# Loading the tiles of a weight ring two at a time

## The edit

The ring keeps its 10 places, now laid out as 5 pairs of neighbours. Tiles at even and odd neighbouring positions of the ring's order are loaded with one transfer of 2 MB where both are plain tiles (39 pairs, 78 tiles); the host lays their rows beside each other in a new input `w_two`. A pair has one semaphore count, so both of its tiles count as loaded together, and it is issued at the place of its first tile, after both old tiles are released. The eight indexer tiles, the indexer-key tile, one key tile beside them and the last gate tile of the ring stay single.

```diff
+PAIRABLE = ("k", "q", "v", "out", "query", "gate")
+TWO = [(a, b) for a, b in zip(IN_RING[0::2], IN_RING[1::2]) if a[0] in PAIRABLE and b[0] in PAIRABLE]
+PARTNER = {a: b for a, b in TWO}
+FIRST = {b: a for a, b in TWO}
+LOADED = {}
+_loads = [0] * RING
+for _n, _tile in enumerate(IN_RING):
+    if _tile in FIRST:
+        LOADED[_tile] = LOADED[FIRST[_tile]]
+    else:
+        _loads[_n % RING] += 16
+        LOADED[_tile] = (_n % RING, _loads[_n % RING])
...
-    ring = sb("ring", [P, RING, SLOT])
+    ring = sb("ring", [P, RING // 2, 2 * SLOT])
...
+    def ring_tile(tile, width=D):
+
+        n = RING_POS[tile]
+        at = D if tile in FIRST else 0 if tile in PARTNER else n % 2 * SLOT
+        return ring[:, n % RING // 2, at:at + width]
...
-                n = RING_POS[kind, k]
-                if n >= RING:
-
-                    before = IN_RING[n - RING]
-                    if before[0] in ("k", "ki"):
-                        turn = TURN[INDEX_KEYS if before[0] == "ki" else before[1]]
-                        sp.wait_ge(lo_ready, PARTS * (turn + 1))
-                    else:
-                        sp.wait_ge(tile_used, used(before))
-                sp.dma_start(ring[:, n % RING, 0:width.get(kind, D)], d["w_" + kind][k]).then_inc(tile_loaded[n % RING], 16)
+                if (kind, k) in FIRST:
+                    continue
+                n, pair = RING_POS[kind, k], (kind, k) in PARTNER
+                for m in range(n, n + 1 + pair):
+                    if m >= RING:
+                        before = IN_RING[m - RING]
+                        released(before)
+                        if before in PARTNER:
+                            released(PARTNER[before])
+                        if before in FIRST and not pair:
+                            released(FIRST[before])
+                if pair:
+                    sp.dma_start(ring_tile((kind, k), 2 * D), d["w_two"][TWO.index(((kind, k), PARTNER[kind, k]))]).then_inc(tile_loaded[n % RING], 16)
+                else:
+                    wide = width.get(kind, D)
+                    sp.dma_start(ring_tile((kind, k), wide), d["w_" + kind][k]).then_inc(tile_loaded[n % RING], 16)
...
-                n = RING_POS[kind, k]
-                pe.wait_ge(tile_loaded[n % RING], 16 * (n // RING + 1))
-                return ring[:, n % RING, :]
+                slot, count = LOADED[kind, k]
+                pe.wait_ge(tile_loaded[slot], count)
+                return ring_tile((kind, k), 2 * IW if kind == "idx" else D)
```

More of the change, by code:

```diff
@@ L340, in _, with released @@
                     ("k", 13): (("subk", SUBK[:, :, :]), ("ple", PLET[:, :, :]))}
+            def released(before):
+                if before[0] in ("k", "ki"):
+                    turn = TURN[INDEX_KEYS if before[0] == "ki" else before[1]]
+                    sp.wait_ge(lo_ready, PARTS * (turn + 1))
+                else:
+                    sp.wait_ge(tile_used, used(before))
             width = {"idx": 2 * IW, "ki": KC * IDIM}
@@ L403, in _ @@
                     n = split_width(h)
-                    w = ring[:, RING_POS[split_tile(h)] % RING, n * u:n * (u + 1)]
+                    w = ring_tile(split_tile(h))[:, n * u:n * (u + 1)]
                     nc.gpsimd.tensor_tensor(WL[:, u, 0:n], w, WH[:, u, 0:n].bitcast(F32), ALU.subtract).then_inc(lo_ready, 1)
@@ L429, in high_parts @@
             def high_parts(h):
-                n, wide = RING_POS[split_tile(h)], split_width(h)
-                act.wait_ge(tile_loaded[n % RING], 16 * (n // RING + 1))
+                wide, (slot, count) = split_width(h), LOADED[split_tile(h)]
+                act.wait_ge(tile_loaded[slot], count)
                 for u in range(PARTS):
@@ L435, in high_parts @@
                         act.wait_ge(part_used, PARTS * (TURN[h] - 1) + u + 1)
-                    nc.scalar.activation(WH[:, u, 0:wide], ring[:, n % RING, wide * u:wide * (u + 1)], ACT.Copy).then_inc(hi_ready, 1)
+                    nc.scalar.activation(WH[:, u, 0:wide], ring_tile(split_tile(h))[:, wide * u:wide * (u + 1)], ACT.Copy).then_inc(hi_ready, 1)
             act.wait_ge(loaded["xq"], 16)
@@ L1271 @@
     }
+    shared["w_two"] = np.stack([np.concatenate([shared["w_" + kind][k] for kind, k in two], axis=1) for two in TWO])
     keys = np.arange(T)
```

## The program it belongs to

```python
h = x
hn = rms_norm(h, norm_mix[i])
proj = hn @ w_in[i]
qa, ka, va, qb, kb, vb, qi, ki, wi = jnp.split(proj, offs, axis=-1)
...
out_a = chunked_relpos_attention(qa, ka, va, rel_bias[i])
...
out_b = dsa_attention(qb, kb, vb, qi, ki, wi)
h = h + jnp.concatenate([out_a, out_b], axis=-1) @ w_out[i]
h = h + peer_ffn(rms_norm(h, norm_ffn[i]), peer_query[i], peer_sub_keys[i], peer_u[i], peer_v[i])
gate = jax.nn.sigmoid(rms_norm(h, norm_ple[i]) @ ple_gate[i])
h = h + gate * (p[i] @ ple_proj[i])
```

## Baseline

| what | value |
|---|---|
| time before, median of 3 runs | 555.26 us (555.26 to 556.84) |
| the profiled execution's own time | 555.66 us |
| its span on the slowest core, number 6 | 554.1 us (cores: 548.0 to 554.1) |
| PE busy | 336.7 us (61%) |
| GpSimd busy | 150.6 us (27%) |
| data moved by this core | 182.76 MB, mean 330 GB/s |
| packets of the queue that carries the weights | 16674, 115.01 MB |
| packets of the queue that carries the gathers | 4608, 67.11 MB |
| median time from issue to landing, key and query-weight tiles | 24.6 us and 29.0 us |

### Profiler output for the unedited kernel

The page is one execution under the profiler, slowest core; times in us unless marked ns, Lnnn a source line. Parts: engine busy times, 40 slices in busy tenths (PEclk is TensorE's granted clock), DMA queues, the critical chain, the costliest instruction groups (busy, mean ns, idle before and its releaser), DMA issues.

```text
span 554.1 us, 7184 instructions; the slowest of 8 cores (548.0 to 554.1 us)
## 1 busy us (share of the span) xinstructions
PE 336.7 (61%) x2620; PEld 199.7 (36%) x2620; DVE 187.4 (34%) x337; ACT 93.0 (17%) x217; POOL 150.6 (27%) x117
## 2 busy tenths in 40 slices
PE   2899998899999998966555003322232233323387
PEld 2778767785898875812002000000000000000031
DVE  0910521341252863100000763335433443443311
ACT  2532325342242312100011001000000000000001
POOL 0883665642154630000000121133221221320000
PEclk9799999998999999986575555555555555555567
DMA  8999999999979999999999999999999999999994
GB/s 221 355 337 342 335 343 310 337 335 349 343 229 334 339 344 341 346 326 329 342 345 343 343 348 335 315 344 341 338 344 338 348 350 344 344 347 345 334 342 163
DMA packets 21604, 182.76 MB, mean 330 GB/s; under 512 B 2673, under 2 KB 3217, under 8 KB 3649
## 3 DMA queue, kind: packets, MB, share of 16 engines
q1 hardware_dynamic: 16674, 115.01, 61.4%
q0 software_dynamic: 4608, 67.11, 35.3%
q10 hardware_dynamic: 288, 0.18, 0.2%
HBM read 182.03 MB, written 0.26 MB: 329 GB/s over the span
## 4 chain that ended last, share of the span: by engine, by line
DMA 51%; PE 34%; DVE 6%; issue 4%; ACT 2%; POOL 1%; SPq 0%; ACTq 0%; DVEq 0%; POOLq 0%
DMA later<-in_uv,expert_index 30%; DMA ring<-in_w_query 10%; DMA ring<-in_w_k 9%; PE bank L900 6%; PE bank L1017 6%; PE bank L962 4%; PE bank L966 4%; PE bank L963 4%; DVE later L864 3%; PE bank L1044 3%; PE bank L1181 2%; DMA gains<-in_gains 2%; PE bank L932 1%; PE bank L922 1%; POOL w_lo L405 1%
## 5 line engine op out<-in xcount | busy, mean ns | idle before, releaser
L405 POOL TENSOR_TENSOR w_lo<-ring,w_hi 128x512 fp32r<-128x512 f32 (+1 forms) x68 | 90.3, 1350 | 76.5 <-ACT w_hi L436 75.7
L1181 PE MATMUL bank<-later,work 128*32 128x512 f32 x160 | 38.7, 1057 | 112.7 <-DVE work L867 112.7
L900 PE MATMUL bank<-ring,own_t 128*32 128x512 f32 x416 | 62.9, 726 | 20.8 <-DMA ring<-in_w_query 15.2
L382 POOL DMA_INDIRECT later<-in_uv,expert_index x20 | 29.7, 1487 | 158.5 <-PE bank L1181 93.6
L962 PE MATMUL bank<-x_hi,w_hi 128*128 128x256 f32 x256 | 68.0, 296 | 6.1 <-ACT w_hi L436 6.1
L864 DVE SCALAR_TENSOR_TENSOR later<-later,work 128x2048 f32<-128x2048 f32 x20 | 45.9, 2296 | 63.0 <-DMA later<-in_uv,expert_index 63.0
L963 PE MATMUL bank<-x_lo,w_hi 128*128 128x256 f32 x256 | 66.4, 290 | 0.0
L1181 PEld LDWEIGHTS bank<-later,work 128*32 128x32 f32 x160 | 4.6, 140 | 145.4 <-issue 145.4
L962 PEld LDWEIGHTS bank<-x_hi,w_hi 128*128 128x128 f32 x256 | 51.1, 200 | 9.1 <-issue 9.1
L1181 PE MATMUL bank<-stage,work 128*32 128x512 f32 x96 | 23.2, 1057 | 49.6 <-DVE work L867 49.6
L436 ACT ACTIVATE w_hi<-ring 128x512 fp32r<-128x512 f32 (+1 forms) x68 | 38.9, 612 | 86.3 <-DMA ring<-in_w_k 55.4
(11 more groups left out here) (196 smaller groups left out, 332.9 us busy)
## 6 DMA issues: line engine op xcount, KB each, us to landing
ring<-in_w_k SPq DMA_DIRECT2D x16, 1024.0 KB, 24.6
ring<-in_w_q SPq DMA_DIRECT2D x16, 1024.0 KB, 24.2
ring<-in_w_query SPq DMA_DIRECT2D x16, 1024.0 KB, 29.0
ring<-in_w_v SPq DMA_DIRECT2D x12, 1024.0 KB, 22.4
ring<-in_w_out SPq DMA_DIRECT2D x11, 1024.0 KB, 19.3
ring<-in_w_gate SPq DMA_DIRECT2D x9, 1024.0 KB, 28.6
ring<-in_w_idx SPq DMA_DIRECT2D x8, 1040.0 KB, 27.0
later<-in_w_v SPq DMA_DIRECT2D x3, 1024.0 KB, 17.0
```

What stands on the lines that cost most here:

```text
L382: nc.gpsimd.indirect_dma_start(PICKED[pick_slot(n)], None, d["uv"], bass.IndirectOffsetOnAxis(ap=IDX[:, n:n + 1], axis=0)).then_inc(picked ...
L405: nc.gpsimd.tensor_tensor(WL[:, u, 0:n], w, WH[:, u, 0:n].bitcast(F32), ALU.subtract).then_inc(lo_ready, 1)
L900: ins = mm(blocks(bank, b), lhsT, w[:, BW * b:BW * (b + 1)], start=first, stop=last)
L1181: ins = mm(blocks(PEERBANK, b), DG[:, g, :], PICKED[pick_slot(g)][:, D + BW * b:D + BW * (b + 1)], start=g == 0, stop=g == PICKS - 1)
```

## Measured

The kernel now needs 0.88% more time.

The changed kernel takes 561.23 us (median of 5 runs, 559.52 to 561.85) against 555.98 us before (5 runs): a ratio of 1.0088, with a 95% interval of 1.0069 to 1.0106. It is about 5 us slower. The profiled execution has a span of 560.3 us on core 7, its slowest.

The account below looks back on a forecast made before the run. DMA was taken to bound the kernel nearly everywhere, its end following from bytes plus the queues' dry time. The sum was 555.3 + 3.1 - 1.4 = 557.0 us, range 552.5 to 561.5 us.

Parts of the forecast that it names:

- the sum: Whole kernel: 555.3 us plus 3.1 for the late landing minus 1.4 for larger packets, giving 557.0 us.
- The place and the way: At 150 to 166 us: late key tile 9 delays key tile 11's split through PE; dry time grows from 3.4 us.
- The landing: Key tile 9, ring position 28, counts as landed only with key tile 10: another 1.05 MB at 342 GB/s, 3.1 us.
- The step that failed: PE to about 160 us: key tile 11's split comes 3.1 us later, dry time grows from 3.4 to about 6.5 us.
- The gain from larger packets: Weight loads of all 39 pairs, 82 MB: 344 GB/s instead of 342 would save 1.4 us.
- eight tiles in flight keep the queues full elsewhere: Outside the dry stretch at 150 to 166 us: eight tiles instead of nine in flight keep the queues full; no cost.
- the last pair of expert-query tiles costs nothing: Before the routing: PE pays one more tile, 1.97 us, counted as nothing with nine gate tiles, 28 us, in flight.

## Review

### Why the prediction was right, and too small

The main cause is one pair of the 39. Key tile 9 is needed as soon as it lands, and as half of a pair with key tile 10 it counts as landed only when both have. With that pair alone in the kernel of before it took 561.4 us; with that pair alone undone in the changed kernel it took 556.05 us; the change took 561.23 us and the kernel before 555.98 us. The forecast was 557.0 us, 1.7 us more than before. The measured loss is 5.25 us, three times as much; that it still lay inside the range, 0.3 us under its upper end of 561.5 us, is luck and not the merit of the sum.

- **The place and the way were right.** The forecast was that the late landing passes through PE to the split of key tile 11, that the ring's loads wait behind this split, and that the DMA queues run dry there. The dry time on the slowest core grew from 3.4 us to 8.7 us between 120 and 166 us. This lost transfer time comes back nowhere: over the 48 cores of the six traces, a core's span is 0.96 us longer for each microsecond that its queues stood dry. The 3.4 us before the change are those of the slowest core; five of the eight cores had at most 0.5 us.
- **The landing was sized right.** It was put at 3.1 us, one more tile of 1.05 MB. With that pair alone, key tile 9 was split 3.0 us later (109.4 against 106.4 us, means over the cores).
- **The step that failed is the one that carried these 3.1 us unchanged through PE, so that the dry time would grow from 3.4 to 6.5 us.** The chain from the split of key tile 9 to the load that waits for the split of key tile 11 stretched as well. In the kernel before, it took 47.2 to 47.3 us on the five cores whose granted clock stayed at 1.00 from 105 to 150 us, and 50.3 to 50.4 us on the three whose clock dropped (to 0.83 from 105 to 115 us). With the change PE idled longer in front of the late tile (busy for 6.9 of the 10 us from 105 to 115 us in the mean of the cores, 8.8 before), the clock dropped on more cores, and seven of eight took 49.2 to 52.5 us; the one that stayed at 1.00 took 47.3 us. The mean went from 48.4 to 50.4 us, 2.0 us more. From the slowest core of before, whose clock had dropped already, to the slowest after, the split came 4.3 us later and the chain took 2.2 us more, 6.5 us together, where the spans differ by 6.2 us. That the clock is the reason is read from these cores and from four matmuls that take 0.85 us in place of 0.48 us right after the wait; no run held the clock fixed. The late tile isn't all that moves the clock: with that pair alone undone the granted clock still averaged 0.91 to 0.98 from 105 to 150 us on seven cores, and the chain took 48.9 us in the mean. With the order of the change and each half counted for itself it took 50.0 us at 0.94 to 1.00; on the slowest core of that run the chain goes through GpSimd and VectorE from 105 to 108 us, and not through this landing.
- **The gain from larger packets, put at 1.4 us, did not come.** With 38 pairs and key tiles 9 and 10 single the kernel took 556.05 us, as long as before, and the weight queue's bytes took 341.8 us with the change and 340.2 us before. From 30 to 105 us, with the queues full, the change moved 333.6 GB/s and the kernel before 335.0; of the four kernels of the experiments, the two with 35 or 38 pairs moved 332.1 and 332.5, the two with at most one transfer of 2 MB moved 336.6 and 336.8. By 0.4 to 1.4% the large ones are the slower ones there, in one trace of each kernel. This would account for the rest of the later split, 110.2 us with 39 pairs against 109.4 us with one. From 170 to 300 us all kernels agree within 338 and 340 GB/s.
- **That eight tiles in flight keep the queues full elsewhere was wrong at one place.** A second dry stretch appeared at 138 to 146 us, where pairs of value tiles wait for two old tiles. In part it is the same dry time seen earlier: with those four pairs undone it vanished, the stretch before the split of key tile 11 grew from 4.8 to 5.9 us on the slowest core, and the kernel still took 559.94 us. Whether the other 1.3 us of the loss belong to these pairs stays open, as the intervals overlap. With all the waits for two old tiles kept, but each half counted for itself, the kernel took 556.84 us.
- **That the last pair of expert-query tiles costs nothing held as far as the runs show.** PE works 3.68 us in place of 1.97 us after that landing, and the DMA share stays at 1.01 from 300 to 320 us with gate tiles, at 326 GB/s against 342 before. No run undid this pair alone, but it is one of the 38 with which the kernel took 556.05 us.

With the terms as they were measured, the sum is 556.0 + 3.0 for the landing + 2.0 for the longer chain + 0.9 for the rest of the later split: 561.9 us against 561.2 us measured. It is put together afterwards, from means over the cores of one trace each.

The section "Why a DMA increments its semaphore by 16 and not by 1" of "DMA: Bandwidth & Descriptors" in the Trainium skill says that only the full count tells that all data of a transfer has landed. The kernels here wait for the full count, and in the trace of the change ScalarE takes key tile 9 at 110.78 us, 0.14 us behind the landing of the whole pair; no run tried a smaller count. The section "Bandwidth" of the same page has 341 GB/s for a transfer of 1 MB and 425 GB/s for one of 16 MB, issued from GpSimd on a core that streams alone; by it, larger transfers would have been faster. With some eight tiles in flight from the sync engine's queue on each of 8 cores the runs differ, 335.0 to 336.8 GB/s at 1 MB against 332 to 334 GB/s with 2 MB, and the measurement decides.

### What to carry to other kernels

Merging transfers moves the landing of the first half to that of the second, so look for the consumer that waits for a landing and carries the chain: here one such tile decided, and the other 38 pairs changed nothing that could be measured, 556.05 us against 556.1. With the queues full and several loads in flight there was nothing for a larger transfer to save: the same bytes took 341.8 us of the queue's time in 11058 packets and 340.2 us in 16674. Where the DMA queues set the time, look for the stretches in which they run dry, by the DMA share in short windows, and price a change by what it adds to them. A delay that makes TensorE idle should be priced with the clock behind it, read from cores on either side of the drop.

### What the runs showed of the hardware

In one execution of one program the cores can differ by TensorE's clock: in the trace of the kernel before, the same stretch of work took 47.2 to 47.3 us on the five cores whose granted clock stayed at 1.00 and 50.3 to 50.4 us on the three where it dropped, with nothing between. What puts a core into the one group or the other, no run here shows. Two transfers of 1 MB back to back also moved slightly more bytes a second from 30 to 105 us than one of 2 MB, 336.8 against 333.6 GB/s, with the queues full in both. A core's transfers did not catch up after a dry stretch: its span grew by 0.96 us for each microsecond, over 48 cores.
